# HGRN2 recurrence of a hybrid decoder layer: chunks of 128 tokens with decays from the chunk's middle, in place of chunks of 64

## The chip, the cores and the metric

One core of one Trainium2 chip runs the whole layer. The metric is the device time of one execution in microseconds. Before the change its median is 1830.82 us over three runs, from 1829.62 to 1832.54.

## The reference

The layer takes x (1 x 2048 x 1024, float32). RMS norm with a shift and a scale, one input projection to attention columns and recurrence columns, sliding-window attention with 16 heads, the HGRN2 recurrence below with 8 heads of 128 key and 128 value columns, a norm and a SiLU gate for each branch, one output projection, and the residual sum. The change touches only the recurrence:

```python
f = lb + (1.0 - lb) * sigmoid(rf)
# C = REC_CHUNK = 64 tokens, k = 1 - f, cumulative sums within a chunk
b = jnp.cumsum(logf, axis=2)
b_last = b[:, :, -1]
q_dec = q * jnp.exp(b)
k_inv = k * jnp.exp(-b)
k_out = k * jnp.exp(b_last[:, :, None] - b)
a = jnp.where(causal, jnp.einsum('bnthk,bnshk->bnhts', q_dec, k_inv), 0.0)
o_intra = jnp.einsum('bnhts,bnshv->bnthv', a, v)
u = jnp.einsum('bnshk,bnshv->bnhkv', k_out, v)
# state_(n+1) = exp(b_last) * state_n + u_n ; s_before = the state ahead of chunk n
o_inter = jnp.einsum('bnthk,bnhkv->bnthv', q_dec, s_before)
o = o_intra + o_inter
```

The chunk is a way of computing: S_t = diag(f_t) S_(t-1) + (1 - f_t) i_t^T and o_t = S_t^T q_t give the same values for any chunk length and any point from which the decays in a chunk are counted.

## The kernel before

The 2048 tokens go in two segments of 1024 (SEGS). In each segment come, one after the other: a stage of large matrix products (the columns for values and gates, by Strassen's seven products, each matmul split into three of high and low parts, L898), the attention stage, and the recurrence stage. After the second segment the output projection ends the program. The recurrence stage of a segment has 16 quads (REC_T): 8 heads by two stretches of 512 tokens (QUAD). A quad is four blocks of 128 tokens (QB) and, before, eight chunks of 64 (CH, NCH). T counts quads through both segments, 0 to 31, and t within one.

Each engine has a program written out by hand, in which semaphores are waited for and counted up; nothing reorders it. Iteration t of the recurrence on TensorE is: project the forget columns of quad t (project_f, 24 matmuls of 128 x 512, L898), transpose the finished rows of quad t-3 (mix_transposes, L1158), output of quad t-2 (outputs), key-query products of quad t-1 and transposes of its keys (chunk_products), transposes of x for other work (L1093), project the query columns of quad t (project_q, L898), the state updates of quad t-1 (chunk_states). last_quads gives the two last quads another order, with pieces of the output projection between.

What belongs to a quad, with its lines before:

- ScalarE and VectorE make log f; VectorE's scan (forget_sums, L2021) sums it within each chunk into b_cum, with chunk_keep setting it back at each chunk's start. ScalarE's decays take e_b = exp(b_cum) (L1444) and exp(-b_cum) (L1446). GpSimd subtracts b_cum from each chunk's last sum (L2529), ScalarE's rest_decays takes the exponential of that (L1451), and GpSimd multiplies both by the key k_f (k_inv L2537, k_out L2539). VectorE's decay_q (L2029) multiplies the projected query by e_b.
- TensorE's chunk_products makes key-query products by 128 x 128 blocks (L1128) and transposes k_out (L1125 for the first quad of a segment, L1133 for the others); ScalarE copies that to k_nat (L1614). VectorE copies the products under the causal mask to a_T (L2347); the mask keeps only pairs within one chunk of 64.
- chunk_states (L1144) makes u of each chunk: a chunk is half of a 128-token block, so the matmul contracts over 64 rows of the array, even chunks into bank 4, odd ones into bank 5.
- carry_states on VectorE takes the eight steps state x decay + u (L2171), and writes the state ahead of each chunk to s_in; state holds it between a head's quads.
- outputs adds, in bank 7, a_T times the values (L1102, four blocks of 128) and q_dec times the state ahead of each chunk (L1109, eight matmuls with a stationary 128 x 64, each into 64 rows of the bank).
- ScalarE sums the squares of the output (mix_squares, L1579), GpSimd takes the inverse root (root_rows, L2444 and L2446), VectorE applies norm and gate (mix_rows).

An fp32 matmul shows in the trace as two MATMUL instructions, each with a weight load (LDWEIGHTS, PEld) of its own; the L898 products are single ones. At the seam, the end of segment 0's recurrence, SP's queue reloads h_f, x's columns, for the next segment; one of its waits there is for k_out of a late quad (kout_ok, L723 and L745), and GpSimd's products are what counts it.

## Time and profile before

| what | value |
|---|---|
| median of 3 runs (lowest, highest) | 1830.82 us (1829.62, 1832.54) |
| span of the profiled execution | 1830.7 us |
| TensorE busy, matmuls | 1796.6 us, 98% |
| TensorE busy, weight loads | 1507.4 us, 82% |
| VectorE busy | 1286.0 us, 70% |
| ScalarE busy | 987.6 us, 54% |
| GpSimd busy | 535.1 us, 29% |
| recurrence stage, segment 0 and 1 | about 535 to 803 us and 1272 to 1538 us |

The profiled execution has no time of its own apart from its span; the span lies 0.1 us under the median of the runs. Busy is the time in which an engine executes; a busy TensorE is not TensorE at its peak, since matmuls are pipelined and a short hole between two of them counts as busy. The chain that ended last follows the work back from the end, at each step to what released it; 89% of the span is TensorE there, 69% the products of L898, and the four groups that the change touches (L1102, L1109, L1128, L1144) have 1 to 2% each.

### The profile page before, as it was taken

What the parts mean: (1) busy time and instruction counts of PE and PEld (TensorE: products, weight loads), DVE (VectorE), ACT (ScalarE), POOL (GpSimd) and SP (SyncE); (2) the same over time, 40 slices, a digit from 0 to 9 for tenths busy, and PEclk for the clock granted to TensorE, in tenths of its full rate; (3) what the DMA queues carried; (4) which work ended last, traced back from release to release, by engine and by line L of the source; (5) the groups of instructions that cost most, each with busy time, mean ns of one, the idle gap of its engine ahead of it and who ended that gap; (6) DMA issues with size and microseconds to landing.
All of it is one profiled execution on the core that took longest, in us unless ns stands there. A gap on an engine that the chain in (4) does not pass through costs nothing.

```text
span 1830.7 us, 29478 instructions
## 1 busy us (share of the span) xinstructions
PE 1796.6 (98%) x10368; PEld 1507.4 (82%) x10368; DVE 1286.0 (70%) x2628; ACT 987.6 (54%) x2127; POOL 535.1 (29%) x857
## 2 busy tenths in 40 slices
PE   6999999999999999999999999999999999999999
PEld 4788888888878888888888888887888888888887
DVE  7966467777766666697546677775775557987987
ACT  5622226877776565652222577777656555343341
POOL 1000026777723233210002567763333321000000
PEclk9999999999999999999999999999999999999999
DMA  9143232222222344344233222131432138278352
GB/s 356 69 162 114 93 121 87 74 74 58 63 96 85 118 137 120 113 167 161 81 121 106 100 74 75 39 87 33 175 99 78 62 131 304 106 251 286 112 178 92
DMA packets 158498, 222.37 MB, mean 121 GB/s; under 512 B 11792, under 2 KB 104336, under 8 KB 150672
## 3 DMA queue, kind: packets, MB, share of 16 engines
q1 hardware_dynamic: 158352, 220.49, 36.1%
q8 instruction: 83, 1.36, 0.3%
q14 instruction: 63, 0.52, 0.1%
HBM read 163.18 MB, written 57.28 MB: 120 GB/s over the span
## 4 chain that ended last, share of the span: by engine, by line
PE 89%; DVE 3%; DMA 3%; issue 2%; ACT 1%; POOL 1%; SPq 0%; DVEq 0%; POOLq 0%; ACTq 0%
PE bank L898 69%; PE bank L1055 3%; PE bank L1044 3%; PE bank L1076 3%; PE bank L1144 2%; PE bank L1128 2%; PE bank L1109 2%; PE bank L1102 1%; PE bank L1008 1%; DMA x_home<-in_x 1%; DMA raw<-in_w_in 1%; PE bank L1158 1%; PE bank L1133 1%; DMA h_f<-x_cols 1%; DVE g_lo L1802 0%
## 5 line engine op out<-in xcount | busy, mean ns | idle before, releaser
L898 PE MATMUL bank<-h_hi,w_hi 128*128 128x512 f32 x512 | 207.3, 405 | 0.2
L898 PE MATMUL bank<-h_lo,w_hi 128*128 128x512 f32 x512 | 200.4, 391 | 0.0
L898 PE MATMUL bank<-h_hi,w_lo 128*128 128x512 f32 x512 | 200.2, 391 | 0.0
L898 PE MATMUL bank<-wq_hi,h_hi 128*128 128x384 f32 x512 | 177.7, 347 | 0.5 <-issue 0.5
L898 PE MATMUL bank<-ob_hi,oa_hi 128*128 128x512 f32 x448 | 175.0, 391 | 0.0
L898 PE MATMUL bank<-ob_hi,oa_lo 128*128 128x512 f32 x448 | 174.4, 389 | 0.0
L898 PE MATMUL bank<-ob_lo,oa_hi 128*128 128x512 f32 x448 | 174.3, 389 | 0.0
L898 PE MATMUL bank<-wq_hi,h_lo 128*128 128x384 f32 x512 | 172.6, 337 | 0.0
L898 PE MATMUL bank<-wq_lo,h_hi 128*128 128x384 f32 x512 | 171.8, 336 | 0.0
L1326 ACT ACTIVATE g_hi<-g_raw 128x2048 fp32r<-128x2048 f32 x36 | 69.0, 1916 | 162.9 <-PE bank L898 155.8
L1485 ACT ACTIVATE sm<-sm,neg_m 128x257 f32<-128x257 f32 x256 | 127.4, 504 | 18.0 <-DVE neg_m L2051 17.9
L2529 POOL TENSOR_TENSOR k_out<-b_cum 128x512 f32<-128x512 f32 x32 | 34.5, 1078 | 328.7 <-DVE b_cum L2021 295.3
L1802 DVE TENSOR_TENSOR g_lo<-g_raw,g_hi 128x2048 fp32r<-128x2048 f32 x36 | 82.9, 2304 | 59.4 <-ACT g_hi L1326 59.4
L898 PEld LDWEIGHTS bank<-h_hi,w_hi 128*128 128x128 f32 x512 | 96.5, 189 | 23.7 <-issue 2.6
L898 PEld LDWEIGHTS bank<-h_lo,w_hi 128*128 128x128 f32 x512 | 96.4, 188 | 20.9
L898 PEld LDWEIGHTS bank<-h_hi,w_lo 128*128 128x128 f32 x512 | 96.7, 189 | 18.7 <-issue 0.5
L1504 ACT ACTIVATE sm<-sm,r_den 128x256 f32<-128x256 f32 x256 | 108.7, 504 | 2.1 <-DVE r_den L2098 2.1
L898 PE MATMUL bank<-g_hi,h_hi 128*128 128x512 f32 x256 | 102.0, 398 | 6.9 <-DVE h_lo L1846 6.6
L2456 POOL TENSOR_TENSOR ang<-pos_f,freq 128x256 f32<-128x256 f32 x2 | 1.2, 616 | 362.6 <-DVE g_lo L1802 362.6
L898 PE MATMUL bank<-g_hi,h_lo 128*128 128x512 f32 x256 | 100.4, 392 | 0.0
L898 PE MATMUL bank<-g_lo,h_hi 128*128 128x512 f32 x256 | 100.4, 392 | 0.0
L898 PEld LDWEIGHTS bank<-ob_hi,oa_hi 128*128 128x128 f32 x448 | 84.1, 188 | 18.2 <-issue 1.0
(257 smaller groups left out, 4832.7 us busy)
## 6 DMA issues: line engine op xcount, KB each, us to landing
g_raw<-in_w_in SPq DMA_DIRECT2D x24, 1024.0 KB, 6.2
raw<-in_w_in SPq DMA_DIRECT2D x16, 1024.0 KB, 8.1
o_lower<-mixed_cols SPq DMA_DIRECT2D x32, 512.0 KB, 6.4
nat_rows<-u SPq DMA_DIRECT2D x48, 256.0 KB, 2.6
raw<-in_w_in SPq DMA_DIRECT2D x8, 1536.0 KB, 6.9
o_upper<-in_w_out SPq DMA_DIRECT2D x24, 512.0 KB, 8.7
wa<-in_w_ada SPq DMA_DIRECT2D x8, 1024.0 KB, 12.0
g_q<-gate_cols SPq DMA_DIRECT2D x64, 128.0 KB, 2.5
```

Of the source, the lines that this page charges most:

```text
L898: mm = pe.matmul(dst, a, b, start=(first and m == 0), stop=(last and m == 2), **more)
L1044: mm = pe.transpose(bank[5 + h // 2][:, at:at + P], sm[j % 2][:, h, half * P:(half + 1) * P], ident[:])
L1055: mm = pe.matmul(bank[7][e * HD:(e + 1) * HD, 0:2 * P], vv[:, j % NBLK + half, :], pT[j % 2][:, e:GH:2, half, :], start=(half == 0), stop= ...
L1076: mm = pe.matmul(bank[2 + h % 2][:, (h // 2) * 2 * P:(h // 2 + 1) * 2 * P], tq[j % 2][lo:lo + HD, h // 2, :], tk[lo:lo + HD, k0:k0 + 2, :] ...
L1109: mm = pe.matmul(bank[7][c * CH:(c + 1) * CH, tokens(q)], q_dec[b][:, t0:t0 + CH], s_at, start=False, stop=True, skip_group_check=True)
L1128: mm = pe.matmul(bank[2][:, tokens(q)], k_inv[b][:, tokens(q)], q_dec[b][:, tokens(q)], start=True, stop=True)
L1144: mm = pe.matmul(bank[4 + c % 2][:, tokens(q)], k_nat[lo:lo + CH, tokens(q)], r_v[b][lo:lo + CH, q, :], start=True, stop=True)
L1326: act.activation(g_hi[w_slot(n, e)][:], src[:], ACT.Copy).then_inc(whi_ok, 1)
L1485: act.activation(sm[j % 2][:, h, 0:2 * P + 1], sm[j % 2][:, h, 0:2 * P + 1], ACT.Exp, bias=neg_m[j % 2][:, h:h + 1], accum_out=den[j % 2][ ...
L1504: a = act.activation(sm[j % 2][:, h, 0:2 * P], sm[j % 2][:, h, 0:2 * P], ACT.Identity, scale=r_den[j % 2][:, h:h + 1])
L1802: dve.tensor_tensor(g_lo[w_slot(n, e)][:], src[:], g_hi[w_slot(n, e)][:].bitcast(F32), ALU.subtract).then_inc(wlo_ok, 1)
L2529: pool.tensor_tensor(k_out[b][:].rearrange("p (c t) -> p c t", t=CH), b3[:, :, CH - 1:CH].to_broadcast([P, NCH, CH]), b3, ALU.subtract).th ...
```

## The change

Line numbers of the changed kernel are its own: the products of L898 are its L902, the other lines move by a few. A chunk now has 128 tokens, one block. Decays within it are counted from its middle: b_cum is still summed over 64 tokens with a reset, so in the second half of a block it is the sum from the middle on; for the first half GpSimd subtracts the sum of that half (mid_sum, which VectorE copies out of b_cum behind the scan). One key product k_inv then serves the key-query products and, transposed, the update; k_out, its subtraction, its Exp (rest_decays) and its product are gone. ScalarE takes to_mid = exp(mid_sum), a 128 x 4 tile, ahead of the two Exp of 128 x 512. The state that TensorE reads is the one scaled to the middle of each chunk, s_mid.

carry_states becomes six instructions: to_mid of the three later chunks times the decay from the middle of the chunk before to its end (128 x 3), four steps s_end = state x to_mid + u, and one scaling of the last to the quad's end. GpSimd's new middle_states makes s_mid = state x to_mid four times, each released by the step before it, ahead of its subtraction in each iteration. TensorE's outputs wait for these (smid_ok) and no longer for the steps. SP's two waits for k_out are for k_inv. The causal mask is that of a whole block.

TensorE, the middle of segment 0 between project_f and project_q, before (s_in and state are the states ahead of the chunks; a shape of 64x128 is a stationary of half width):

```order
L898 MATMUL bank<-h_lo,w_hi 128x512
L1158 MATMUL bank<-ident,r_mix 128x128 x4
L1102 MATMUL bank<-r_v,a_T 128x128 x4
L1109 MATMUL bank<-state,q_dec 64x128
L1109 MATMUL bank<-s_in,q_dec 64x128 x7
L1128 MATMUL bank<-q_dec,k_inv 128x128 x4
L1133 MATMUL bank<-ident,k_out 128x128 x4
L1093 MATMUL bank<-ident,xb 128x128 x4
L898 MATMUL bank<-h_hi,w_hi 128x512
```

And the same place now:

```order
L902 MATMUL bank<-h_lo,w_hi 128x512
L1156 MATMUL bank<-ident,r_mix 128x128 x4
L1106 MATMUL bank<-r_v,a_T 128x128 x4
L1110 MATMUL bank<-s_mid,q_dec 128x128 x4
L1128 MATMUL bank<-q_dec,k_inv 128x128 x4
L1133 MATMUL bank<-ident,k_inv 128x128 x4
L1097 MATMUL bank<-ident,xb 128x128 x4
L902 MATMUL bank<-h_hi,w_hi 128x512
```

The eight half-width matmuls became four whole ones on s_mid, and the transposes read k_inv; the order of the groups is the same. The state's update behind project_q, before (eight matmuls that contract over 64 rows each, which the listing's shape does not show):

```order
L898 MATMUL bank<-h_hi,w_hi 128x512
L898 MATMUL bank<-h_hi,w_lo 128x512
L898 MATMUL bank<-h_lo,w_hi 128x512
L1144 MATMUL bank<-r_v,k_nat 128x128 x8
L898 MATMUL bank<-h_hi,w_hi 128x512
```

And now:

```order
L902 MATMUL bank<-h_hi,w_hi 128x512
L902 MATMUL bank<-h_hi,w_lo 128x512
L902 MATMUL bank<-h_lo,w_hi 128x512
L1143 MATMUL bank<-r_v,k_nat 128x128 x4
L902 MATMUL bank<-h_hi,w_hi 128x512
```

Eight became four with 128 rows, between the same neighbours.

GpSimd, one iteration in the middle of segment 0, before (in brackets the semaphores that each waits for):

```order
L2529 TENSOR_TENSOR k_out<-b_cum 128x512 [waits k_turned,bcum_ok]
L2444 TENSOR_SCALAR o_var<-o_ss 128x4 [waits rmix_ok,oss_ok,c_in_ok]
L2446 TENSOR_TENSOR o_rinv<-o_var,minus_half 128x4 [waits orinv_ok]
L2537 TENSOR_TENSOR k_inv<-k_f,k_inv 128x512 [waits kf_ok,enb_ok]
L2539 TENSOR_TENSOR k_out<-k_f,k_out 128x512 [waits erest_ok]
```

And now:

```order
L2512 TENSOR_SCALAR s_mid<-state,to_mid 128x128 [waits st_ok,o_ok]
L2512 TENSOR_SCALAR s_mid<-s_end,to_mid 128x128 [waits st_ok] x3
L2534 TENSOR_TENSOR b_cum<-b_cum,mid_sum 128x4x64 [waits midsum_ok]
L2439 TENSOR_SCALAR o_var<-o_ss 128x4 [waits rmix_ok,oss_ok,c_in_ok]
L2441 TENSOR_TENSOR o_rinv<-o_var,minus_half 128x4 [waits orinv_ok]
L2541 TENSOR_TENSOR k_inv<-k_f,k_inv 128x512 [waits kf_ok,enb_ok]
```

The four scalings s_mid stand first, ahead of the subtraction (now of half the size) and of the inverse root; one product is left of two.

The diff, cut to the parts named above:

```diff
 CH = 64
-NCH = QUAD // CH
+STEPS = QB + 2
...
+        mid_sum = keep("mid_sum", [P, QB])
+        to_mid = [keep(f"to_mid{i}", [P, QB]) for i in range(2)]
...
+        (s_mid0, _, e_b0, q_dec0, s_mid1, s_end, e_b1, q_dec1), at = row(
+            AT_W + 2 * GQ * 4, ("s_mid0", [P, QB, RK], F32), ("gap0", [P, QB, RK], F32), ("e_b0", [P, QUAD], F32),
+            ("q_dec0", [P, QUAD], F32), ("s_mid1", [P, QB, RK], F32), ("s_end", [P, QB, RK], F32),
+            ("e_b1", [P, QUAD], F32), ("q_dec1", [P, QUAD], F32))
...
-                    sp.wait_ge(kout_ok, base + REC_T)
+                    sp.wait_ge(kinv_ok, base + REC_T)
...
-                    sp.wait_ge(kout_ok, base + REC_T)
+                    sp.wait_ge(kinv_ok, base + REC_T)
...
             def outputs(T, t):
...
-                pe.wait_ge(st_ok, NCH * (T + 1))
+                pe.wait_ge(smid_ok, QB * (T + 1))
                 for q in range(QB):
-                    for c in range(2):
-                        t0 = q * P + c * CH
-                        s_at = state[:, h, :] if j == 0 and q == 0 and c == 0 else s_in[b][:, 2 * q + c, :]
-                        mm = pe.matmul(bank[7][c * CH:(c + 1) * CH, tokens(q)], q_dec[b][:, t0:t0 + CH], s_at,
-                                       start=False, stop=True, skip_group_check=True)
+                    mm = pe.matmul(bank[7][:, tokens(q)], q_dec[b][:, tokens(q)], s_mid[b][:, q, :], start=False, stop=True,
+                                   skip_group_check=True)
                 mm.then_inc(o_ok, 1)
...
             def chunk_products(s, T, t):
...
-                pe.wait_ge(kout_ok, T + 1)
...
-                        mm = pe.transpose(bank[3][:, tokens(q)], k_out[b][:, tokens(q)], ident[:])
+                        mm = pe.transpose(bank[3][:, tokens(q)], k_inv[b][:, tokens(q)], ident[:])
                     mm.then_inc(k_turned, 1)
...
             def chunk_states(s, T, t):
...
-                geq(pe, st_ok, NCH * T)
-                for c in range(NCH):
-                    lo, q = CH * (c % 2), c // 2
-                    mm = pe.matmul(bank[4 + c % 2][:, tokens(q)], k_nat[lo:lo + CH, tokens(q)], r_v[b][lo:lo + CH, q, :],
-                                   start=True, stop=True)
+                geq(pe, st_ok, STEPS * T)
+                for q in range(QB):
+                    mm = pe.matmul(bank[4][:, tokens(q)], k_nat[:, tokens(q)], r_v[b][:, q, :], start=True, stop=True)
                 mm.then_inc(u_ok, 1)
...
             def decays(s, t):
                 T, b = s * REC_T + t, t % 2
-                act.wait_ge(bcum_ok, T + 1)
-                geq(act, st_ok, NCH * (T - 1))
+                act.wait_ge(midsum_ok, T + 1)
+                geq(act, st_ok, STEPS * (T - 1))
+                geq(act, smid_ok, QB * (T - 1))
+                act.activation(to_mid[b][:], mid_sum[:], ACT.Exp)
+                act.wait_ge(mid_ok, T + 1)
                 act.activation(e_b[b][:], b_cum[:], ACT.Exp).then_inc(eb_ok, 1)
                 geq(act, ak_ok, T - 1)
+                geq(act, k_turned, T - 1)
                 act.activation(k_inv[b][:], b_cum[:], ACT.Exp, scale=-1.0).then_inc(enb_ok, 1)
-
-            def rest_decays(s, t):
-                T, b = s * REC_T + t, t % 2
-                act.wait_ge(rest_ok, T + 1)
-                act.activation(k_out[b][:], k_out[b][:], ACT.Exp).then_inc(erest_ok, 1)
...
                         decays(s, t)
-                        rest_decays(s, t)
...
                 dve.tensor_tensor_scan(b_cum[:], chunk_keep[:], f_r[:], 0.0, ALU.mult, ALU.add).then_inc(bcum_ok, 1)
+                dve.wait_ge(bcum_ok, T + 1)
+                dve.tensor_copy(mid_sum[:].unsqueeze(2), b_cum[:].rearrange("p (q t) -> p q t", t=P)[:, :, CH - 1:CH]
+                                ).then_inc(midsum_ok, 1)
...
             def carry_states(s, T, t):
 
-                h, j, b = t // QUADS, t % QUADS, t % 2
+                h, b, at = t // QUADS, t % 2, STEPS * T
+                lasts = e_b[b][:].rearrange("p (q t) -> p q t", t=P)[:, 0:QB - 1, P - 1:P]
+                dve.wait_ge(eb_ok, T + 1)
+                later = to_mid[b][:, 1:QB].unsqueeze(2)
+                dve.tensor_tensor(later, later, lasts, ALU.mult).then_inc(st_ok, 1)
                 dve.wait_ge(u_ok, T + 1)
-                for c in range(NCH):
-                    src = state[:, h, :] if j == 0 and c == 0 else s_in[b][:, c, :]
-                    if c < NCH - 1:
-                        dst = s_in[b][:, c + 1, :]
-                    elif j < QUADS - 1:
-                        dst = s_in[b + 1][:, 0, :]
-                    else:
-                        dst = state[:, h, :]
-                    if c == 0:
-                        geq(dve, o_ok, T - 1)
-                    geq(dve, st_ok, NCH * T + c)
-                    if c == NCH - 1:
-                        geq(dve, o_ok, T)
-                    dve.scalar_tensor_tensor(dst, src, e_b[b][:, c * CH + CH - 1:c * CH + CH],
-                                             bank[4 + c % 2][:, (c // 2) * P:(c // 2 + 1) * P],
+                geq(dve, smid_ok, QB * T)
+                for q in range(QB):
+                    dve.wait_ge(st_ok, at + q + 1)
+                    src = state[:, h, :] if q == 0 else s_end[:, q - 1, :]
+                    dve.scalar_tensor_tensor(s_end[:, q, :], src, to_mid[b][:, q:q + 1], bank[4][:, tokens(q)],
                                              ALU.mult, ALU.add).then_inc(st_ok, 1)
+                dve.wait_ge(st_ok, at + QB + 1)
+                dve.wait_ge(smid_ok, QB * T + 1)
+                dve.tensor_scalar(state[:, h, :], s_end[:, QB - 1, :], e_b[b][:, QUAD - 1:QUAD], None, ALU.mult
+                                  ).then_inc(st_ok, 1)
...
+            def middle_states(s, T, t):
+
+                h, b = t // QUADS, t % 2
+                geq(pool, o_ok, T - 1)
+                for q in range(QB):
+                    pool.wait_ge(st_ok, STEPS * T + q + 1)
+                    src = state[:, h, :] if q == 0 else s_end[:, q - 1, :]
+                    pool.tensor_scalar(s_mid[b][:, q, :], src, to_mid[b][:, q:q + 1], None, ALU.mult).then_inc(smid_ok, 1)
...
+                    if t >= 2:
+                        middle_states(s, T - 2, t - 2)
...
                     if t < REC_T:
-                        pool.wait_ge(bcum_ok, T + 1)
-                        geq(pool, k_turned, T - 1)
-                        b3 = b_cum[:].rearrange("p (c t) -> p c t", t=CH)
-                        pool.tensor_tensor(k_out[b][:].rearrange("p (c t) -> p c t", t=CH),
-                                           b3[:, :, CH - 1:CH].to_broadcast([P, NCH, CH]), b3, ALU.subtract
-                                           ).then_inc(rest_ok, 1)
+                        pool.wait_ge(midsum_ok, T + 1)
+                        early = b_cum[:].rearrange("p (q t) -> p q t", t=P)[:, :, 0:CH]
+                        pool.tensor_tensor(early, early, mid_sum[:].unsqueeze(2).to_broadcast([P, QB, CH]), ALU.subtract
+                                           ).then_inc(mid_ok, 1)
...
                     if t < REC_T:
                         pool.wait_ge(enb_ok, T + 1)
                         pool.wait_ge(kf_ok, T + 1)
                         pool.tensor_tensor(k_inv[b][:], k_f[:], k_inv[b][:], ALU.mult).then_inc(kinv_ok, 1)
-                        pool.wait_ge(erest_ok, T + 1)
-                        pool.tensor_tensor(k_out[b][:], k_f[:], k_out[b][:], ALU.mult).then_inc(kout_ok, 1)
...
-    causal = ((s <= t) & (s // CH == t // CH)).astype(np.int32)
+    causal = (s <= t).astype(np.int32)
```

## Rows read from the trace of the kernel before

**Rows 1.** The page's first line: span and instructions.

```profile
span 1830.7 us, 29478 instructions
```

**Rows 2.** Stretches (us): length; PE, PEld, DVE, ACT, POOL busy (instructions); granted clock; DMA.

```profile
535.00:803.00 268.00, 265.68 (x1723) 222.04 (x1722) 178.01 (x389) 166.73 (x338) 83.19 (x101) 0.99 0.40 126
...
1272.00:1538.00 266.00, 264.45 (x1699) 218.93 (x1698) 173.68 (x384) 156.26 (x312) 81.13 (x79) 1.00 0.37 122
```

**Rows 3.** The chain of waits, two iterations of segment 0: start us, us, what, instructions.

```profile
660.25 1.09 PE bank L1144 x16
661.34 0.58 PE bank L1093 x4
661.92 5.48 PE bank L898 x24
667.40 0.44 PE bank L1158 x4
667.84 0.89 PE bank L1102 x8
668.73 1.02 PE bank L1109 x16
669.76 1.09 PE bank L1128 x8
...
678.26 5.67 PE bank L898 x24
```

**Rows 4.** The chain of waits at the end of segment 1.

```profile
1516.48 0.89 PE bank L1128 x8
```

**Rows 5.** Timeline, TensorE's weight loads: start us, us, engine line op, shapes, count.

```profile
667.57 0.97 PEld L1102 LDWEIGHTS bank<-r_v,a_T 128*128 128x128 f32 x8
...
671.45 0.19 PEld L898 LDWEIGHTS bank<-h_hi,w_hi 128*128 128x128 f32 x1
```

**Rows 6.** Timeline, state steps and the state's output that waits for them.

```profile
744.88 0.35 DVE L2171 SCALAR_TENSOR_TENSOR s_in<-state,e_b,bank 128x128 f32<-128x128 f32 x1 [0.35 <-PE bank L1144]
...
751.76 0.32 PE L1109 MATMUL bank<-state,q_dec 128*64 128x128 f32 x1
```

**Rows 7.** Lines of GpSimd, all run: busy us, mean ns of one, idle before.

```profile
L2529 POOL TENSOR_TENSOR k_out<-b_cum 128x512 f32<-128x512 f32 x32 | 34.5, 1078 | 328.7 <-DVE b_cum L2021 295.3 <-ACT o_sq L1579 33.4
...
L2461 POOL TENSOR_SCALAR turns<-turns 128x256 f32<-128x256 f32 x2 | 1.7, 867 | 0.3 <-POOL turns L2459 0.3
```

**Rows 8.** Lines L2444 and L2464 on GpSimd: duration min/median/max in ns.

```profile
L2444 POOL TENSOR_SCALAR o_var<-o_ss x32: 193/194/1612, 557.6 to 1530.5; 128x4 f32<-128x4 f32 x32
...
L2464 POOL TENSOR_SCALAR cosv<-turns x6: 851/2363/2700, 237.7 to 985.5; 128x256 f32<-128x256 f32 x6
```

**Rows 9.** Timeline, middle of segment 0: state steps behind a copy, scan, table load.

```profile
654.80 1.22 DVE L2021 TENSOR_TENSOR_SCAN b_cum<-chunk_keep,f_r 128x512 f32<-128x512 f32 x1
...
656.03 1.28 ACT L1444 ACT_TABLE_LOAD   x1
...
662.57 2.64 DVE L2171 SCALAR_TENSOR_TENSOR s_in<-s_in,e_b,bank 128x128 f32<-128x128 f32 x7
```

**Rows 10.** Lines of VectorE: a copy of 128x4.

```profile
L2042 DVE COPY sm<-sink_bc 128x4 f32<-128x4 f32 x64 | 10.9, 171 | 27.7 <-issue 27.2 <-PE bank L1076 0.6
```

**Rows 11.** Timeline at the seam of the segments.

```profile
779.21 2.65 DVE L2171 SCALAR_TENSOR_TENSOR s_in<-s_in,e_b,bank 128x128 f32<-128x128 f32 x7
...
798.08 2.29 DVE L1874 TENSOR_TENSOR s_f<-h_f 128x2048 f32<-128x2048 f32 x1 [0.20 <-DVE h_f L1832]
...
798.82 1.61 POOL L2444 TENSOR_SCALAR o_var<-o_ss 128x4 f32<-128x4 f32 x1 [12.52 <-ACT o_sq L1579]
```

**Rows 12.** The chain of waits at the seam.

```profile
780.70 0.34 SPq L495
...
781.09 11.57 DMA h_f<-x_cols
...
802.73 0.66 PE bank L1158 x4
```

More of the change, by code:

```diff
@@ L212, in hybrid_layer @@
                                                                ("r_v0", "r_v1", "rg_w0", "rg_w1")))
-        (s_in0, e_b0, q_dec0, s_in1, e_b1, q_dec1), at = row(
-            AT_W + 2 * GQ * 4, ("s_in0", [P, NCH, RK], F32), ("e_b0", [P, QUAD], F32), ("q_dec0", [P, QUAD], F32),
-            ("s_in1", [P, NCH, RK], F32), ("e_b1", [P, QUAD], F32), ("q_dec1", [P, QUAD], F32))
+        (s_mid0, _, e_b0, q_dec0, s_mid1, s_end, e_b1, q_dec1), at = row(
+            AT_W + 2 * GQ * 4, ("s_mid0", [P, QB, RK], F32), ("gap0", [P, QB, RK], F32), ("e_b0", [P, QUAD], F32),
+            ("q_dec0", [P, QUAD], F32), ("s_mid1", [P, QB, RK], F32), ("s_end", [P, QB, RK], F32),
+            ("e_b1", [P, QUAD], F32), ("q_dec1", [P, QUAD], F32))
         assert at <= AT_U
-        (k_inv0, k_inv1, k_out0, k_out1, k_nat, a_T, r_mix0, r_mix1, o_sq), at = row(
-            AT_U, *((n, [P, QUAD], F32) for n in ("k_inv0", "k_inv1", "k_out0", "k_out1", "k_nat")),
+        (k_inv0, k_inv1), at = row(AT_U, *((n, [P, QUAD], F32) for n in ("k_inv0", "k_inv1")))
+        (k_nat, a_T, r_mix0, r_mix1, o_sq), at = row(
+            at + 2 * QUAD * 4, ("k_nat", [P, QUAD], F32),
             *((n, [P, QB, RK], F32) for n in ("a_T", "r_mix0", "r_mix1", "o_sq")))
@@ L1170, in out_part @@
                     elif n == 0 and e == 1:
-                        done, count = ((st_ok, NCH * R_END), (st_ok, NCH * R_END), (rmix_ok, QB * R_END), (ot_ok, R_END))[c]
+                        done, count = ((st_ok, STEPS * R_END), (st_ok, STEPS * R_END), (rmix_ok, QB * R_END), (ot_ok, R_END))[c]
                         pe.wait_ge(done, count)
```

14 lines of the change are left out of this document (6 added, 8 removed).

## The prediction

> **What bounds the kernel now.** I read the stage windows first. In the two stretches of the recurrence [rows 2] TensorE is busy 265.68 of 268 us and 264.45 of 266 us, at a granted clock of 0.99 to 1.00 (the 2.4 GHz level); VectorE has 178 and 174 us, ScalarE 167 and 156, GpSimd 83 and 81. So time goes only where TensorE's own stream gets shorter or where it is made to wait. The second view is the chain of waits in the middle of a segment [rows 3]: every piece is TensorE, back to back. From it a reader takes the price of each group. Eight instructions of the within-chunk output (L1102, four fp32 matmuls in two instructions each, whole array) take 0.89 us. The sixteen half-width ones of the state's output (L1109, stationary 128 x 64) take 1.02, the sixteen half-height ones of the state's update (L1144, 64 rows) 1.09: two halves run side by side, so a pair costs about what one whole matmul costs. But there is more. The key-query group L1128, whole array and eight instructions, takes 1.09 when it follows L1109, and 0.89 where the end of the program puts it behind a projection [rows 4]. A projection of 24 matmuls takes 5.67 right behind L1144 and 5.48 elsewhere; four transposes 0.58 behind L1144 against 0.44 [rows 3]. Each border between half tiles and the whole array leaves a hole of 0.1 to 0.2 us.
>
> **What the change does to TensorE's stream.** There are 32 quads (two segments of 16). The order listing shows that L1109 and L1144 go from eight half matmuls to four whole ones; everything else on TensorE keeps its place. Before and after prices, all from the chain:
> - state's output, 32 x (1.02 - 0.89) = 4.2 us
> - key-query group, behind L1109 in 29 of 32 quads (the first of each segment and the last quad have another order), 29 x (1.09 - 0.89) = 5.8
> - state's update, 32 x (1.09 - 0.89) = 6.4
> - what follows the update: 28 x (5.67 - 5.48) = 5.3 for a projection or other 512-wide work, 4 x (0.58 - 0.44) = 0.6 for transposes
>
> Sum 22.3 us. No row shows a whole-array fp32 group straight before a 512-wide one. The nearest row below is 5.48 behind transposes [rows 3], which gives the 5.3 us; the other end is that the 5.67 stays, and the sum is 17.0. I take the former: transposes are whole-array work too.
>
> One thing could turn this round: the weight loads. The eight loads of L1102 take 0.97 us together [rows 5] and run beside its 0.89 us of matmuls. The Trainium skill (TensorE: Matmul & The Clock Gate, Part 3) says that a weight load overlaps a running matmul only when it goes to other rows of the array; by that the half-height groups would hide their loads and the whole-array ones would not, and the sum would be a loss. The trace has whole-array loads overlapped, so for the sum the row decides; what it would be the other way stands with the rivals.
>
> **The other engines.** VectorE per quad: four of eight state steps go (2.64 us for seven [rows 9], so 0.38 each), and three small ones come: the copy of the middle sums (128x4), a 128x3 product, both near 0.17 us by a 128x4 copy [rows 10], and one 128x128 scaling, at most 0.35. It gets about 0.8 us shorter. ScalarE loses one 128x512 Exp and gets a 128x4 one. GpSimd loses a subtraction of 1.08 us [rows 7] and a product and gets half that subtraction and four 128x128 scalings. None of these is the bound; what counts is whether TensorE must wait for them.
>
> *Decays.* The first Exp now waits for the copy, and the second for GpSimd's subtraction. The scan ends at 654.80 + 1.22 = 656.02, and ScalarE loads its Exp table until 657.31 [rows 9]. Copy 0.17 and subtraction (between 0.5 and 1.08) end by then; the small Exp adds about 0.2. The query scaling waits for the projection anyway, which ends at 660.25 [rows 3]. Hidden with 2 us to spare; and the key product is wanted only by the next L1128, at 669.76 [rows 3].
>
> *States.* This is the new chain: VectorE's recurrence, then GpSimd's scaling, then L1109. At present the steps begin at 744.88 and TensorE asks at 751.76, 6.88 us later [rows 6]; three quads begin later, behind a copy (662.57 to 668.73, 6.16 us [rows 3, 9]). TensorE will ask 0.39 us sooner (0.20 + 0.19). What does a 128x128 scaling cost on GpSimd? The trace has none. Below: 0.19 us for 128x4 [rows 8]. Above: 2.70 us, the longest of a 128x256 product by a constant [rows 8]. The nearest free one is a 128x256 subtraction, 0.87 us [rows 7]; on the line between 0.19 and 0.87 a 128-wide one costs 0.53. Four make 2.1 us, with the 0.17 us product before them 2.3, against 6.49 (5.77 in the tight quads). Hidden; were the four at the upper end, it would be a stall (below). VectorE's own new wait is for the first of the four: the state's last scaling overwrites what it reads. Behind it the gate product is queued, on which no piece of the chain waits; and the first scaling is done before the four steps are.
>
> *DMA.* No transfer is added. Two waits of the SP queue (the reload at the seam, the weights of the output phase) go from the second key product to the first.
>
> *The seam of the segments.* Here the chain is not TensorE's. The state's output waits for the steps that end at 779.21 + 2.65 = 781.86 [rows 11]. And its transposes at 802.73 come after a reload (11.57 us from 781.09) that starts once SP has issued at 780.70 behind the key product [rows 12], which hangs on a load of x and not on TensorE's recent work. What TensorE wins after 760 is lost there: three updates with what follows (0.39 each), two state outputs with key-query group (0.33 each), and one output alone, 2.0 us. The reload starts about 0.3 us sooner, because the second product is gone although the Exp comes later. Net loss 1.6.
>
> 22.3 - 1.6 = 20.7; I round down to 20 for small waits at the seam and in the last quads, where the state steps end just before they are wanted. Profiled span 1830.7 [rows 1], median of the runs 1830.82, 0.1 apart: **forecast 1811 us**, own range 1807 to 1815 (bounds 22.3 + 1, and 17.0 - 1.6).
>
> **Rivals.**
> *GpSimd ends last (slower).* Each scaling waits for the step before it, four in a row in front of L1109. For it: GpSimd is held up while VectorE reads two operands from SBUF: the 128x4 scaling of 0.19 us took 1.61 from 798.82 on, until a 128x2048 sum of VectorE begun at 798.08 was over [rows 11], and the 128x256 product had a median of 2.36 [rows 8]. At 2.36 the four end 9.6 us after the start, 3.1 us late; 28 quads x 3.1 = 87, less 20: 1898. It decides from (6.49 + 0.72 - 0.17) / 4 = 1.76 us per scaling. Against: in that window VectorE reads PSUM with its steps; the only long two-operand SBUF work is one gate product behind them. Chance 0.03. The Trainium skill (GPSIMD Engine Reference, Key points) says that the two engines share SBUF interfaces, names two SBUF inputs as a contention, and advises VectorE for elementwise work; the row at 798.82 agrees with the contention.
> *Whole-array loads stand alone (slower).* If a load and its matmul did not overlap, a group would cost at least its eight loads one after the other; one lasts 0.19 us [rows 5], 1.5 us in all, and 64 groups 0.48 us dearer make 31 us: 1862. Against: the 0.97 us for eight. 0.01. This is the page's rule on loads above.
> *The holes stay.* They might come from the semaphore waits in front of L1144 and L1128, not from the tile shape. Then the stream hardly changes (pairs are spaced like whole matmuls) and the time is 1830 to 1832. Against: L1102 and L1128 in [rows 4] have such waits and no hole. 0.06.
> *The seam and the end take more.* GpSimd gets four scalings behind its key product close to where VectorE takes up operations on 128x2048, like the one of 2.29 us at 798.08 [rows 11]; if a scaling is caught behind one in the two quads at the seam and the two at the end, 1 to 2.3 us each: 1815 to 1820. 0.13.
> *Half as many, half the time.* If whole matmuls went at the pace of half ones, 32 x (0.51 + 0.55) = 34 us, 1797. L1102 speaks against it. 0.03.
>
> **How the numbers follow.** Forecast 0.74, the rivals as given. The range takes in the forecast's own bounds and the seam: 1805 to 1820. A measurement of this kernel tells 0.2% (3.7 us) from no change. Faster: 0.74 + 0.13 + 0.03 = 0.90; same 0.06; slower 0.04.
>
> **What will show it.** Right: L1109's and L1144's successors with eight instructions at 0.89, L1128 at 0.89 everywhere, the projection behind the update near 5.48, the period of a quad in the second segment down by 0.7 us, TensorE waiting for GpSimd at the seam alone. Wrong: holes of 0.1 us where the shape is now the same; scalings over 1.4 us; TensorE idle before the state's output in mid-segment.

## The result and the profile after

The changed kernel takes **1821.15 us** (median of 4 runs, 1820.37 to 1822.2) against 1830.77 of the kernel before in the same comparison: ratio 0.9949, 95% interval 0.9935 to 0.9963. Forecast was 1811 us, range 1805 to 1820: faster as said, by half of what was said, and the time is outside the range. The page of the changed kernel begins:

```profile
span 1818.9 us, 28523 instructions
...
PE 1776.2 (98%) x9856; PEld 1507.1 (83%) x9856; DVE 1267.6 (70%) x2596; ACT 973.6 (54%) x2127; POOL 573.3 (32%) x953
```

One execution's time lies 1.8 us above its span here (1820.7 for this span), and as much in another run of the kernel before (1827.6 for 1825.8, e10 below). So the span of 1830.7 in [rows 1] belongs to an execution of some 1832.5 us (estimate from these two), not to the median that it lies 0.1 under. The two stretches of the recurrence, by windows (length; PE, PEld, DVE, ACT, POOL busy; granted clock; DMA), answer to [rows 2]:

```profile
535.00:803.00 268.00, 257.54 (x1473) 224.58 (x1472) 171.64 (x373) 161.05 (x339) 107.34 (x150) 0.99 0.41 127
1272.00:1538.00 266.00, 263.35 (x1476) 226.76 (x1477) 167.09 (x370) 153.04 (x315) 95.59 (x127) 1.00 0.42 139
```

TensorE was busy 265.68 and 264.45 us there; now it is idle for 10 us in the first stretch and for 2.7 in the second. So the engine that bounds is now made to wait. First the middle of a segment, TensorE's timeline (start us, us, engine, line, operation, tiles, count). Matmuls overlap, so the price of a group is the distance from its start to the next one's:

```profile
649.13 0.60 PE L1156 MATMUL bank<-ident,r_mix 128*128 128x128 f32 x4
649.57 1.06 PE L1106 MATMUL bank<-r_v,a_T 128*128 128x128 f32 x8
650.46 1.06 PE L1110 MATMUL bank<-s_mid,q_dec 128*128 128x128 f32 x8
651.35 1.06 PE L1128 MATMUL bank<-q_dec,k_inv 128*128 128x128 f32 x8
652.25 0.60 PE L1133 MATMUL bank<-ident,k_inv 128*128 128x128 f32 x4
...
658.62 1.05 PE L1143 MATMUL bank<-r_v,k_nat 128*128 128x128 f32 x8
659.51 0.60 PE L1097 MATMUL bank<-ident,xb 128*128 128x128 f32 x4
659.86 0.48 PE L902 MATMUL bank<-h_hi,w_hi 128*128 128x512 f32 x1
```

Within-chunk output 0.89, state's output 0.89, key-query group 0.90, update 0.89, the transposes behind it 0.35. [rows 3] counts by the chain of waits, which puts a hole to another group than the distance of starts does. The same view of the kernel before:

```profile
667.67 1.06 PE L1102 MATMUL bank<-r_v,a_T 128*128 128x128 f32 x8
668.66 1.09 PE L1109 MATMUL bank<-s_in,q_dec 128*64 128x128 f32 x16
669.69 1.16 PE L1128 MATMUL bank<-q_dec,k_inv 128*128 128x128 f32 x8
670.68 0.60 PE L1133 MATMUL bank<-ident,k_out 128*128 128x128 f32 x4
```

By starts that is 0.99, 1.03 and 0.99: a hole of 0.1 us stands on each side of the half-width group, where the chain showed 0.89, 1.02 and 1.09. The sum is about 3.0 either way and 2.68 now, and the update went from 1.09 to 0.89: for these four groups the forecast holds to a hundredth of a microsecond each. Then GpSimd's scalings, all of them (duration min/median/max in ns), and who waited for them:

```profile
L2512 POOL TENSOR_SCALAR s_mid<-s_end,to_mid x96: 599/603/3227, 548.4 to 1515.2; 128x128 f32<-128x128 f32 x96
L2512 POOL TENSOR_SCALAR s_mid<-state,to_mid x32: 610/611/613, 547.8 to 1513.4; 128x128 f32<-128x128 f32 x32
...
  PEld bank L1110: 11.8, 7
  PE bank L1110: 10.3, 5
```

The median is 0.60 us, as estimated (0.53). The longest is 3.23, and TensorE waited 10.3 us in five places. Two of them carry nearly all. Quad 14, at the seam, on three engines:

```profile
773.28 1.27 POOL L2541 TENSOR_TENSOR k_inv<-k_f,k_inv 128x512 f32<-128x512 f32 x1 [1.26 <-ACT k_inv L1447]
...
773.32 1.25 DVE L2156 TENSOR_TENSOR to_mid<-to_mid,e_b 128x3 f32<-128x3 f32 x1
...
775.91 3.81 POOL L2512 TENSOR_SCALAR s_mid<-s_end,to_mid 128x128 f32<-128x128 f32 x2
...
776.44 0.69 DVE L2319 SCALAR_TENSOR_TENSOR rg_w<-o_sq,rg_w 128x512 f32<-128x512 f32 x1
777.04 2.28 DVE L1802 TENSOR_TENSOR g_raw<-g_raw 128x2048 f32<-128x2048 f32 x1
...
779.77 2.07 PE L1110 MATMUL bank<-s_mid,q_dec 128*128 128x128 f32 x8 [4.72 <-POOL s_mid L2512]
781.63 1.57 PE L1128 MATMUL bank<-q_dec,k_inv 128*128 128x128 f32 x8
783.04 0.60 PE L1133 MATMUL bank<-ident,k_inv 128*128 128x128 f32 x4
```

Read it from the top. VectorE's product of 128x3 elements takes 1.25 us (0.15 in mid-segment) while GpSimd's key product runs from 773.28 to 774.55. Then the last two scalings take 3.81 us together: the last begins when VectorE's gate product has begun and ends at 779.72, 0.39 us after the 128x2048 subtraction is over at 779.32. TensorE stands still for 4.72 us, and the two groups behind it go at 1.86 and 1.41 in place of 0.89 each. Why, the windows show: the granted clock is 0.50 (the 1.2 GHz level) behind each of the two long waits.

```profile
554.00:556.00 2.00, 2.00 (x11) 2.00 (x11) 0.00 (x0) 0.00 (x0) 0.00 (x0) 0.50 0.06 17
...
780.00:782.00 2.00, 2.00 (x10) 2.00 (x11) 0.00 (x0) 0.12 (x1) 0.00 (x0) 0.50 1.00 408
```

The first of these is the other place, quad 0, the beginning of segment 0's recurrence:

```profile
548.37 4.85 POOL L2512 TENSOR_SCALAR s_mid<-s_end,to_mid 128x128 f32<-128x128 f32 x3
...
548.91 0.69 DVE L2319 SCALAR_TENSOR_TENSOR rg_w<-o_sq,rg_w 128x512 f32<-128x512 f32 x1
549.52 0.86 DVE L2122 TENSOR_SCALAR xb<-xb,x_rinv 128x1024 f32<-128x1024 f32 x1
550.30 2.35 DVE L1891 TENSOR_TENSOR w_lo<-raw,w_hi 128x1024 fp32r<-128x1024 f32 x2
...
553.28 1.44 PE L1110 MATMUL bank<-s_mid,q_dec 128*128 128x128 f32 x8 [4.28 <-POOL s_mid L2512]
554.51 1.91 PE L1128 MATMUL bank<-q_dec,k_inv 128*128 128x128 f32 x8
```

Three scalings take 4.85 us, until 553.22, beside the gate product, a normalization and two weight splits of VectorE, which end at 552.65. The Trainium skill (SBUF — State Buffer, section SBUF: two separate sides) says that VectorE and GpSimd share one pair of SBUF ports as an exclusive lock, held for a whole instruction, for VectorE's operations with two SBUF inputs among others. The rows of both quads agree: a scaling beside such operations ends only after the last of them, by 0.39 us at quad 14 and 0.57 at quad 0.

The theory after this reading: the stream of TensorE gained what was forecast, about 20 us; some 10 were lost at quads 0 and 14 to scalings held up by VectorE and to the low clock behind the waits. Rivals: TensorE would have stood there anyway, for the reload or for VectorE (then taking the scalings away returns nothing); or the scalings are slow there for a reason of their own.

### The profile page after: what moved, and what is told of

Read it like the earlier page. It is cut to its first block and busy times, and to the rows that moved or that the text cites. A ratio compares the mean times of both kernels' runs of the same rounds, so it can differ in the third digit from the quotient of the medians.

```text
span 1818.9 us, 28523 instructions
## 1 busy us (share of the span) xinstructions
PE 1776.2 (98%) x9856; PEld 1507.1 (83%) x9856; DVE 1267.6 (70%) x2596; ACT 973.6 (54%) x2127; POOL 573.3 (32%) x953
## 5 line engine op out<-in xcount | busy, mean ns | idle before, releaser
L902 PE MATMUL bank<-h_hi,w_hi 128*128 128x512 f32 x512 | 206.0, 402 | 0.2
L902 PE MATMUL bank<-h_lo,w_hi 128*128 128x512 f32 x512 | 199.9, 390 | 0.0
L902 PE MATMUL bank<-h_hi,w_lo 128*128 128x512 f32 x512 | 199.5, 390 | 0.0
L902 PE MATMUL bank<-wq_hi,h_hi 128*128 128x384 f32 x512 | 176.9, 346 | 0.5 <-issue 0.5
L902 PE MATMUL bank<-ob_hi,oa_hi 128*128 128x512 f32 x448 | 175.0, 391 | 0.0
L902 PE MATMUL bank<-ob_hi,oa_lo 128*128 128x512 f32 x448 | 174.4, 389 | 0.0
L902 PE MATMUL bank<-ob_lo,oa_hi 128*128 128x512 f32 x448 | 174.3, 389 | 0.0
L902 PE MATMUL bank<-wq_hi,h_lo 128*128 128x384 f32 x512 | 171.9, 336 | 0.0
L902 PE MATMUL bank<-wq_lo,h_hi 128*128 128x384 f32 x512 | 171.1, 334 | 0.0
L902 PEld LDWEIGHTS bank<-h_lo,w_hi 128*128 128x128 f32 x512 | 96.1, 188 | 20.7
L902 PEld LDWEIGHTS bank<-h_hi,w_hi 128*128 128x128 f32 x512 | 96.3, 188 | 20.2 <-issue 2.4
L902 PEld LDWEIGHTS bank<-h_hi,w_lo 128*128 128x128 f32 x512 | 96.3, 188 | 18.6 <-issue 0.5
L902 PE MATMUL bank<-g_hi,h_hi 128*128 128x512 f32 x256 | 101.9, 398 | 6.9 <-DVE h_lo L1840 6.6
L2534 POOL TENSOR_TENSOR b_cum<-b_cum,mid_sum 128x256 f32<-128x256 f32 x32 | 20.8, 651 | 259.3 <-DVE mid_sum L2016 259.3
L902 PE MATMUL bank<-g_hi,h_lo 128*128 128x512 f32 x256 | 100.4, 392 | 0.0
L902 PE MATMUL bank<-g_lo,h_hi 128*128 128x512 f32 x256 | 100.4, 392 | 0.0
L902 PEld LDWEIGHTS bank<-ob_hi,oa_hi 128*128 128x128 f32 x448 | 84.1, 188 | 18.3 <-issue 0.9
```

Source lines behind the costliest of these rows:

```text
L902: mm = pe.matmul(dst, a, b, start=(first and m == 0), stop=(last and m == 2), **more)
L2534: pool.tensor_tensor(early, early, mid_sum[:].unsqueeze(2).to_broadcast([P, QB, CH]), ALU.subtract).then_inc(mid_ok, 1)
```

## The experiments

Each is a small edit, of the changed kernel where nothing else is said.

**e1: the scalings on VectorE.**

```diff
+                    dve.tensor_scalar(s_mid[b][:, q, :], src, to_mid[b][:, q:q + 1], None, ALU.mult).then_inc(smid_ok, 1)
...
                     dve.scalar_tensor_tensor(s_end[:, q, :], src, to_mid[b][:, q:q + 1], bank[4][:, tokens(q)],
...
-                        middle_states(s, T - 2, t - 2)
```

> The changed kernel with the four scalings of the state on VectorE, each right ahead of the step that reads the same source, in place of GpSimd. Theory A (stalls): mid-segment TensorE's stream is 0.71 to 0.77 us shorter per quad, as forecast; the rest of the gain was lost where GpSimd's scalings are held up behind VectorE's work on two SBUF operands, in the first quad of segment 0 (TensorE waits 4.28 us) and at the seam (4.72 us), each time with the granted clock at 0.50 for some 2.5 us after the wait. Then the waits of TensorE for the scaled states fall under 1 us at the first quad and about 1.5 at the seam (VectorE's own chain grows by 3 x 0.3 us), the clock stays near 1.0 there, and the time is 1809 to 1813 us. Rival B (seam floor): TensorE would stand still there for other reasons (the reload, VectorE's splits for the next segment), so taking GpSimd out returns little: 1818 to 1822. Rival C (VectorE becomes late): its 1.2 us more per quad make the query scaling or the masked copy late in mid-segment: the period of a quad grows above 15.83 and 15.36 us.

Measured: 1810.96 us (1809.04 to 1812.4), ratio to the kernel before 0.9899, interval 0.9882 to 0.9915. The gain is twice that of the change. The wait at quad 0 is gone, at quad 14 it is 1.99 us, and the middle of a segment is as short as before the edit; this kernel's chain of waits (start us, us, what) gives the prices:

```profile
659.84 0.89 PE bank L1110 x8
660.74 0.89 PE bank L1128 x8
...
668.00 0.89 PE bank L1143 x8
668.89 5.46 PE bank L902 x24
```

The projection behind the update costs 5.46, where [rows 3] had 5.67 and the forecast said 5.48. Rivals B and C fall. One expectation did not hold: the clock was not near 1.0 behind the 1.99 us wait, it was 0.50 from 772 to 774.

**e2: scalings on GpSimd, but VectorE waits for them in the first and the two last quads.**

```diff
                         carry_states(s, T - 2, t - 2)
+                    if t == 2 or t >= REC_T:
+                        dve.wait_ge(smid_ok, QB * (T - 1))
```

> The changed kernel, scalings on GpSimd, with one wait more on VectorE: in the first quad of each segment and in the last two, VectorE starts its gate product and the splits behind it only when the four scalings are done. It tells contention from slow scalings: Theory A: without VectorE's two-operand work beside them the four scalings last 2.4 us together (mid-segment 2.35) and not 5.4, 5.0, 4.5 and 4.4 (quads 0, 14, 15, 30); TensorE's waits fall by 2 to 3 us at quads 0 and 14 and by 0.5 at 15 and 30, the low clock behind them is shorter or gone, and the time is 1811 to 1816. Rival B (seam floor): scalings are short but the time stays at 1819 to 1822, because VectorE's delayed splits are then late by as much. Rival D: the scalings stay long (over 1 us each) with VectorE standing still; then it isn't contention.

Measured: 1812.34 us (1811.68 to 1812.54), ratio 0.9903, interval 0.9888 to 0.9918. With VectorE at its state steps alone the scalings at quad 14 take 2.35 us in all, as in mid-segment:

```profile
772.23 0.61 POOL L2514 TENSOR_SCALAR s_mid<-state,to_mid 128x128 f32<-128x128 f32 x1 [0.19 <-DVE to_mid L2156]
772.82 1.76 POOL L2514 TENSOR_SCALAR s_mid<-s_end,to_mid 128x128 f32<-128x128 f32 x3
```

Rivals B and D fall: it was contention, and it counted. One wait on VectorE returns 8.8 us; TensorE's waits are 1.20 at quad 0 and 2.25 at quad 14.

**e3: the state's output in half-width matmuls again.**

```diff
-                    mm = pe.matmul(bank[7][:, tokens(q)], q_dec[b][:, tokens(q)], s_mid[b][:, q, :], start=False, stop=True,
-                                   skip_group_check=True)
+                    for c in range(2):
+                        t0 = q * P + c * CH
+                        mm = pe.matmul(bank[7][c * CH:(c + 1) * CH, tokens(q)], q_dec[b][:, t0:t0 + CH], s_mid[b][:, q, :],
+                                       start=False, stop=True, skip_group_check=True)
```

> The changed kernel with the state's output as eight half-width matmuls (stationary 128 x 64, into 64 rows of the bank) in place of four whole ones; same arithmetic, same waits. Holes by the tile shape: this output takes 1.02 again in place of 0.89, the key-query group behind it 1.09 in place of 0.89 in 29 quads: 4.2 + 5.8 = 10 us, less about 0.7 at the places where TensorE waits anyway: 1829 to 1831. Rival (holes come from semaphore waits, or from something else that the change removed): 1820 to 1822.

Measured: 1829.87 us (1828.16 to 1834.94), 8.7 above the changed kernel, as expected.

```profile
650.52 1.06 PE L1106 MATMUL bank<-r_v,a_T 128*128 128x128 f32 x8
651.51 1.09 PE L1112 MATMUL bank<-s_mid,q_dec 128*64 128x128 f32 x16
652.53 1.16 PE L1130 MATMUL bank<-q_dec,k_inv 128*128 128x128 f32 x8
653.52 0.60 PE L1135 MATMUL bank<-ident,k_inv 128*128 128x128 f32 x4
```

The three groups take 3.00 us from start to start, 2.68 before the edit, with the same waits: 0.10 of the difference is in front of L1112, 0.13 in it, 0.09 behind. These are the 0.99, 1.02 and 0.99 of the kernel before; the expectation, by the chain, had both holes behind the group. So they come with the half tiles and not from the waits, and the rival "the holes stay" falls. (Shape and number of the matmuls change together here, so the 0.13 within the group is not shown to be the shape's alone.)

**e4: the state's update in half-height matmuls again.**

```diff
-                for q in range(QB):
-                    mm = pe.matmul(bank[4][:, tokens(q)], k_nat[:, tokens(q)], r_v[b][:, q, :], start=True, stop=True)
+                for c in range(2 * QB):
+                    lo, q = CH * (c % 2), c // 2
+                    mm = pe.matmul(bank[4 + c % 2][:, tokens(q)], k_nat[lo:lo + CH, tokens(q)], r_v[b][lo:lo + CH, q, :],
+                                   start=True, stop=True)
```

> The changed kernel with the state's update as eight matmuls over 64 rows each, alternating between two banks, in place of four over 128; the steps read only the first bank, so the second half of each block is left out of the state (the work on VectorE and GpSimd is unchanged). Holes by the tile shape: the update takes 1.09 in place of 0.89, the projection behind it 5.67 in place of 5.48: 6.4 + 5.9 = 12.3, less about 1 at the seam: 1831 to 1833. Rival: 1820 to 1822; between them, about 1827, if only the hole in front of the group (0.2) is there and the projection keeps its time.

Measured: 1835.64 us (1834.09 to 1837.18), 14.5 above the changed kernel and 2.6 above the range expected. In mid-segment the update is back at 1.09:

```profile
660.33 1.16 PE L1144 MATMUL bank<-r_v,k_nat 64*128 64x128 f32 x16
661.42 0.66 PE L1097 MATMUL bank<-ident,xb 128*128 128x128 f32 x4
```

Twelve quads there take 4.74 us more, 0.39 each, the price expected. The excess is not in the stream: the seam is 3.5 us longer, and the stretch from the segment's last transposes to the second recurrence 3.9. TensorE waits for other work in both, and behind these waits the granted clock stays low:

```profile
788.00:790.00 2.00, 2.00 (x11) 2.00 (x11) 0.30 (x2) 1.07 (x8) 0.70 (x2) 0.50 1.02 391
...
1044.00:1052.00 8.00, 6.85 (x25) 6.73 (x26) 4.35 (x16) 4.55 (x15) 7.15 (x14) 0.57 0.00 0
```

The changed kernel is back at 1.00 from 783 us on, and at 1.00 from 1044 to 1052. That the edit does this is not shown: the second place has a low clock in the first profile of the kernel before as well (0.58 from 1038 to 1042) and none in its second.

**e5: the 128x3 product earlier.** The kernel of e1, with the product moved ahead of its own quad's query scaling.

```diff
                 dve.wait_ge(eb_ok, T + 1)
...
+                dve.tensor_tensor(later, later, lasts, ALU.mult)
                 dve.wait_ge(rq_ok, T + 1)
...
-                dve.tensor_tensor(later, later, lasts, ALU.mult).then_inc(st_ok, 1)
```

> Scalings on VectorE as in the first experiment, and the small 128x3 product of a quad moved from the head of its state steps to the head of its query scaling, two iterations earlier. In the first experiment this product lasted 1.25 us at quad 14 (0.15 in mid-segment) while GpSimd's 1.27 us key product ran, and it stood in front of the scalings that TensorE waits for. Theory (contention also works the other way, and this is what is left of the seam's wait): TensorE's wait at quad 14 falls from 1.99 to about 0.75 us, the granted clock behind it stays nearer 1.0, the time falls by 1.2 to 2.7 from 1811: 1808 to 1810. Rival: VectorE's other work takes the place, the wait stays near 2 and the time at 1810 to 1812.

Measured: 1810.0 us (1808.92 to 1810.37), ratio 0.9895, interval 0.9878 to 0.9911; from e1 it can't be told. The product is short now, and the next operation of VectorE takes its place:

```profile
768.30 1.27 POOL L2543 TENSOR_TENSOR k_inv<-k_f,k_inv 128x512 f32<-128x512 f32 x1 [1.26 <-ACT k_inv L1447]
...
767.74 0.16 DVE L2025 TENSOR_TENSOR to_mid<-to_mid,e_b 128x3 f32<-128x3 f32 x1
767.82 0.69 DVE L2028 TENSOR_TENSOR q_dec<-bank,e_b 128x512 f32<-128x512 f32 x1
768.43 1.23 DVE L2161 TENSOR_SCALAR s_mid<-state,to_mid 128x128 f32<-128x128 f32 x1
...
771.45 1.16 PE L1110 MATMUL bank<-s_mid,q_dec 128*128 128x128 f32 x8 [1.54 <-DVE s_mid L2161]
```

The first scaling ends at 769.66, 0.09 us after GpSimd's key product; the others take 0.29. The wait of 1.54 us lies between the theory (0.75) and the rival (near 2): VectorE's next operation did take the place, as the rival said, and the clock stayed at 1.00, as the theory said. So the hold-up works both ways: in e1 the product paid, here the first scaling.

**e6 and e9: the query scaling behind the state steps.** The kernel of e5, in the last quad of both segments (e6, shown) or of segment 0 alone (e9).

```diff
                         carry_states(s, T - 2, t - 2)
+                    if t == REC_T:
+                        decay_q(s, t - 1)
...
-                    if t < REC_T:
+                    if t < REC_T - 1:
                         decay_q(s, t)
```

> The one before, and in the last quad of each segment the query scaling (0.69 us) goes behind the state steps of the quad before. Theory: at the seam TensorE waits for VectorE's chain alone, so the states of quad 14 come 0.69 us earlier and the wait there is 0.1 us or gone; the key-query group of quad 15 is asked for 0.9 us after the state's output starts, so the later query scaling costs up to 0.3 us: 0 to 0.7 us less than the kernel before it. Rival: the query scaling becomes the late one, 0 to 0.7 us more.

> The fifth experiment's kernel (scalings on VectorE, small product early) with the query scaling behind the state steps in the last quad of segment 0 alone. In the sixth experiment this took TensorE's wait at quad 14 from 1.54 to 0.27 us, and the same move at the end of segment 1 made a wait of 1.18 us in front of the last key-query group. Theory: the first stays, the second goes: 0.5 to 1.2 us less than the sixth, 1809 to 1810 us; a version that beats both kernels by some 11 and 20 us. Rival: what is won at quad 14 is waited for behind it (1.11 us in front of the next segment's first product), and it is 1810 to 1811 like the fifth and sixth.

Measured: 1810.86 us (1810.36 to 1811.26) and 1810.2 (1808.25 to 1812.69), ratios 0.9901 and 0.9893. The wait at quad 14 falls to 0.27 and 0.28 us, and TensorE waits 1.1 us soon behind it, in front of the next segment's first product. In e6 the late query scaling makes a new wait of 1.18 us at the end:

```profile
1494.85 1.16 PE L1128 MATMUL bank<-q_dec,k_inv 128*128 128x128 f32 x8 [1.18 <-DVE q_dec L2028]
```

In e6 the query scaling does become late, as its rival said, but at the other end. For e9 the rival's time holds, and this piece of its chain of waits shows why:

```profile
771.11 12.13 DMA h_f<-x_cols
```

This is the seam's reload, issued behind the last quad's key product; TensorE's 1.1 us are a wait for a ScalarE operation (u, L1360) that stands behind its work on what the reload brings. Counted from quad 13's within-chunk output, it starts at 13.7 us in e9, and at 13.8 in e5 and in the second profile of the kernel before; the segment's last transposes come at 35.24, 35.82 and 35.43. So of the 1.26 us won at quad 14, 0.58 are left there, too little to see in the times. With the collisions gone, the reload is the floor under the seam, and the order of VectorE's work only moves the wait in front of it.

**e8: GpSimd with both repairs.** e2 with the product of e5.

> Scalings on GpSimd, with VectorE's wait of the second experiment in the first and the two last quads, and the small product moved as in the fifth. Theory: quad 0's wait (1.20 us) goes, quad 14's falls from 2.25 to about 1.1, and 1.2 to 2.4 us are gained on 1812.3: 1810 to 1811. If GpSimd is as good a place as VectorE once nothing runs beside it, this is within 1.5 us of the fifth experiment; if the scaling's own 0.6 us (0.29 on VectorE) counts at the seam, it stays 1 to 3 us behind.

Measured: 1813.36 us (1808.93 to 1813.83), ratio 0.991, interval 0.9894 to 0.9926: no gain over e2. Quad 0 still waits 1.19 and quad 14 2.19, because the scalings stand behind GpSimd's own key product (771.03 to 772.30 at quad 14; at quad 0 three small operations of x's norm come between), whatever VectorE does earlier. The expectation missed that queue.

**e7 and e10: the beginning of the recurrence.** In the first profile of the kernel before, TensorE waited 1.83 us for k_nat there, in the changed ones 0.67 to 0.69, with the two quads 3.7 us shorter in e1. e7 puts an Exp back on ScalarE (kernel of e1); e10 is the kernel before once more.

```diff
             def recurrence(s):
+                if s == 0:
+                    act.activation(f_r[:], b_cum[:], ACT.Exp)
```

> Scalings on VectorE as in the first experiment, and one more Exp of 128x512 on ScalarE at the start of segment 0's recurrence, where the kernel before has the Exp of its first quad (its result is not used). It asks why the first TensorE wait of the recurrence, before the first state's update, was 1.83 us before and 0.69 us in all changed kernels, and the clock at 0.50 behind it. Theory (that Exp delays ScalarE's arrival at the border of the stages): the first Tanh of the gate starts some 2.6 to 3.2 us after attention's last output row rather than 2.01, TensorE waits 1.3 to 1.9 us for the turned keys, the clock falls, and this stretch is 1.5 to 2.5 us longer. Rival (it was GpSimd's second product or something else of before): 2.01 and 0.68 us as in the first experiment.

> The kernel before once more, for a second profile. In its first profile the recurrence of segment 0 began with a TensorE wait of 1.83 us and a granted clock of 0.50 behind it; all changed kernels show 0.67 to 0.69 there, also with an Exp put back. If this is the kernel, the second profile shows 1.83 again. If it was the landing of attention's last row writes in that one execution (3.16 us from the last row to the first gate Tanh, 2.01 in the others), the second shows 2.0 and 0.7, and this stretch is 2.3 us shorter without any change, the span near 1828.

Measured: e7 1810.77 us (one run) with 0.67 us of wait, so the Exp wasn't it. The second profile of the kernel before (1827.6 us, span 1825.8) has it short too:

```profile
541.36 1.16 PE L1144 MATMUL bank<-r_v,k_nat 64*128 64x128 f32 x16 [0.69 <-ACT k_nat L1614]
```

It was that one execution, in which the gate's first Tanh began 3.16 us after attention's last row, and 2.0 in the other eleven profiles. The first profile of the kernel before is thus longer by 2.7 us in this place alone, and comparisons of stretches are better made with the second.

## Why the prediction was wrong

Starts of TensorE's groups, read from each trace, give the lengths of the stretches (us; quads count from 0, a stretch goes from the within-chunk output of one quad to that of another, but the first and the fourth begin at the segment's first key-query group):

| stretch | before, second profile | changed | e1 | e9 |
|---|---|---|---|---|
| segment 0, start to quad 1 | 24.96 | 30.20 | 23.99 | 23.95 |
| quad 1 to 13 | 199.69 | 191.40 | 191.42 | 191.42 |
| quad 13 to 15 (seam) | 24.33 | 28.93 | 26.47 | 23.49 |
| segment 1, start to its third quad | 40.71 | 40.39 | 39.87 | 39.71 |
| its third quad to quad 29 | 179.19 | 170.75 | 170.75 | 170.76 |
| quad 29 to the last transposes | 34.45 | 34.01 | 33.11 | 33.41 |

- **TensorE's stream: right.** Twelve quads gain 8.29 us and eleven 8.44, 0.69 and 0.77 each; the forecast had 0.72 for a quad with a projection behind the update. The lower bound (the projection stays at 5.67) is out. e3 and e4 show both halves of the sum one at a time. The Trainium skill (TensorEngine Tiling (Array Packing), Key Properties) says that a change of tiling mode drains TensorE; the holes of 0.1 us by starts, gone here and back in e3, agree with it, though the traces show the holes and not a drain.
- **The rivals of loads that stand alone and of half the time: wrong,** as forecast; the whole-array groups take 0.89 wherever the clock is 1.00.
- **Decays: right in mid-segment.** ScalarE's table load in the same iteration ended at 655.81, the subtraction took 0.61 and was done at 655.42. At quad 0 they are not hidden: the query scaling begins 3.12 us after the start of the update there, 2.13 in the second profile of the kernel before, and the 128x3 product behind it, beside GpSimd's key product, takes 1.28. So the chain of states starts late there.
- **States: right in mid-segment, wrong as a rule for all quads.** Four scalings take 2.35 us against 2.1 estimated, well inside the slack. But the step looked at what runs beside the steps in mid-segment, and then wrote "Hidden". Of the gate product behind them it asked only whether the chain waits for it, not whether it holds up the scalings. It didn't put the new chain against VectorE's queue at the segment's first quad: there TensorE asks 1.1 us after the first scaling begins (6.5 in mid-segment), and the gate product and the weight splits stand right behind the steps. In the one profile at hand TensorE asked 6.71 us after the first step at this place, 4.90 in the second, so it looked roomier than it is. Cost, by the table: 5.2 us against the kernel before, 6.2 against e1.
- **The seam: the failed term.** It was sized as what TensorE wins and loses there, 1.6 us, with 1 to 2.3 per caught scaling in a rival at 0.13. A scaling caught behind the gate product *and* the 128x2048 operation lasts 3.23, the small product in front 1.25 instead of 0.17, and the clock at 0.50 adds about 1.5 (1.86 + 1.41 - 2 x 0.89). The seam grew by 4.6 us. What the term did count came about: without collisions (e9) the stretch from quad 13 to the segment's last transposes is 35.24 us against 35.43, so what TensorE wins there is lost to the reload, as said; the reload starts 0.1 us sooner and not 0.3. The row that warns of the collisions was in the prediction, the 128x4 scaling of 1.61 us at 798.82 [rows 11], but it went into two rivals and not into the sum.
- **The rival of the seam and the end (1815 to 1820, chance 0.13)** is what happened, in three of its four quads: the last scaling takes 3.23 and 2.76 us at quads 14 and 15 and 2.69 at quad 30, 0.60 at quad 31. It did not have quad 0, nor the low clock, and the time is 1.2 us above its range.
- **GpSimd ends last in every quad (1898):** did not come; its price of 1.76 per scaling is reached by 7 of 128, three of them in mid-segment, where the slack takes them.
- **Against the forecast's own sum:** without the collisions (e1, e5) the kernel takes 1810 to 1811 us. The forecast of 1811 is the time of the change with its scalings on another engine, or with one more wait on VectorE, not of the change as written.

Best of the kernels run are e5 (0.9895) and e9 (0.9893), 11 us ahead of the changed one and 19 of the one before; e1, e5, e6 and e9 can't be told apart.

## What to carry to other kernels

Work that is moved to GpSimd in front of the engine that bounds must be checked against VectorE's queue in every place of the schedule, the first and last turns above all, where the order of the loop's middle doesn't hold; a median duration hides it, the longest of the group (3.23 against 0.60) shows it at once. A wait of a few microseconds on the bounding engine can cost more than its length, because the clock behind it may be halved (0.50 behind waits of 1.99, 4.28 and 4.72 us here); count the groups behind the wait too. And where half-tile matmuls stand between whole-array ones, price both borders, not the group.

## What was not expected

- The hold-up works against VectorE as well: 0.15 us of product took 1.25 to 1.28, and a TENSOR_SCALAR of 0.29, with one tensor operand, took 1.23 (e5), each until GpSimd's product was over. The Trainium skill (SBUF — State Buffer, section SBUF: two separate sides) names operations of VectorE in a two-port performance mode beside those with two SBUF inputs; no row here tells in which mode this one ran.
- TensorE's clock behind a wait isn't told by the wait's length alone. It was 0.50 after waits of 4.28 and 4.72 us and after 1.99 in e1, and 1.00 after 2.25 in e2, as this row of e2 shows (the wait is from 772.38 to 774.63). Why is open.

```profile
774.00:780.00 6.00, 5.37 (x35) 1.00 0.99 361
```

- Two profiles of the same kernel differ by 4.9 us of span (1830.7 and 1825.8), most of it at two borders of stages, 2.7 and 1.9 us. In the first the granted clock is 0.59 from 543 to 547 and 0.58 from 1038 to 1042; in the second it is 1.00 at both borders.
